# RWKV key norm by a block matrix of ones, with the inverse root taken through Ln and Exp

## The chip, the core and the metric

The kernel runs on one core of a Trainium2 chip. The metric is the device time of one execution in microseconds (us); shown times are medians of several runs. The engines are TensorE (PE, the matrix array, with its weight loads listed as PEld), VectorE (DVE), ScalarE (ACT), GpSimd (POOL) and SyncE (SP, which here only starts weight transfers). They run side by side and wait for one another through semaphores.

## The reference, cut to what matters

The program is two transformer-like blocks over 512 tokens of width 1024, in float32. The change lies in the second block, in the RWKV-7 time mix of 16 heads of 64 channels:

```python
kk = heads(k * k_k)                                   # heads of 64 channels
kk = kk / jnp.maximum(jnp.sqrt(jnp.sum(kk * kk, axis=-1, keepdims=True)), 1e-12)
k = k * (1.0 + (a - 1.0) * k_a)
y = wkv7_scan(r_h, heads(decay), k_h, v_h, -kk, kk * a_h)
mean = jnp.mean(y, axis=-1, keepdims=True)
var = jnp.mean(jnp.square(y - mean), axis=-1, keepdims=True)
y = ((y - mean) * lax.rsqrt(var + GN_EPS)).reshape(B, S, RWKV_DIM)
```

So two inverse roots are needed: one of the sum of squares of the key over each head and token (the key norm), and one of the variance of the output over each head and token (the group norm, "gn" in the code).

## The kernel before, in words

**Layout.** Activations of the second block are kept with channels on the 128 partitions: a tile of 128 channels (two heads) by 512 tokens. Products with large weights are done as three products of rounded halves (`mm3`, L820): each weight piece is split into `hi` by ScalarE (a copy, `stream_more`, L1491) and `lo` by VectorE (a subtraction, `stream_more`, L2096), and 8 x 3 matmuls of 512 columns make one tile of output. Small products (`mm`) are done in full float32.

**The RWKV stage.** It is a loop over four quarters, `for q in range(4)`, in each of the four engine programs (TensorE L1125, ScalarE L1768, VectorE L2442, GpSimd L2024). A quarter is 256 channels, four heads, two tiles (n = 0, 1). Its order on TensorE is: the small decay and `a` products, the projection k1, the projection r0, the sums of squares (`by_head`, L1135), r1, v0 with the product that spreads the key norm over the channels in its middle (`spread`, L1142), the turning of the output of the quarter before (`rwkv_out`, L1145), v1; then transposes of `b_h` and `k_h` ("tb", "tk"), the chunk products ("low", "gram"), and from there a long chain of 64x64 products. The projection k0 of the next quarter is woven into its end.

**The key norm.** ScalarE squares the scaled key into `t1_q` (L1775, L1779). `by_head` (L1044) takes, for each of 4 token tiles and 2 channel tiles, the squares as weights and two columns of ones as the moving operand, which gives 16 sums per token on the partitions. VectorE bounds them below (L2466), ScalarE takes their square root (L1790), VectorE their reciprocal (L2470), and `spread` (L1052) turns them back by 16 products against the identity into two PSUM tiles with channels on the partitions. VectorE multiplies those with the key (L2476).

**The group norm of the quarter before.** It goes through the same place in the order: ScalarE takes the root of 16 words per partition (`root`, L1536, called at L1788), VectorE the reciprocal and the scaling of the output (`norm_scale`, L2422), GpSimd multiplies by the gate and adds a term (`scale_output`, L2017, two instructions at L2021 and L2022), and TensorE waits for that before `rwkv_out` turns the result (L1105). For the last quarter the same stands behind the loop (L1836, L2596, L1346).

**What orders the work.** Each engine runs its program as written, in order. A PSUM bank is taken in turn by each numbered job (`job`, `claim`): a job waits until the job eight places before it has been read. `mix_of` on ScalarE copies a projection out of PSUM twice (L1723, L1724), and `mix_of` on VectorE mixes a token with its predecessor (L2408). `then(...)` waits for the instruction's own completion. ScalarE keeps one set of function tables at a time; where the next function is not in the loaded set, a table load (`ACT_TABLE_LOAD`) stands before it.

Of the kernel before, what the change touches and what calls it, by code (L numbers as in the profile page):

```python
# [36 lines left out]
ALU = mybir.AluOpType  # L37
ACT = mybir.ActivationFunctionType
# [61 lines left out]
def build_program(nc, d, x_saved, fc_saved, out):  # L100

    with ExitStack() as ctx:
# [298 lines left out]
        def job(*key):  # L401
            J[key] = total[0]
            total[0] += 1

        def twice(q, *kinds):
            for kind in kinds:
                for n in range(2):
                    job(q, kind, n)

        for q in range(4):  # L410
            if q == 0:
                job(q, "k", 0)
            twice(q, "decay", "a")
            job(q, "k", 1)
            job(q, "r", 0)
            job(q, "ss")
            job(q, "r", 1)
            twice(q, "kk")
            job(q, "v", 0)
            if q:  # L420
                twice(q - 1, "out")
            job(q, "v", 1)
            twice(q, "tb", "tk", "low")
            for c in range(TT):
                for x in range(2):
                    job(q, "gram", c, x)
            twice(q, "tv")
            for lev, kinds in enumerate((("pa",), ("pa", "pd"), ("pa", "pd"))):
                for g in range(2):
                    for kind in kinds:  # L430
                        job(q, kind, g, lev)
                if lev == 0:
                    job(q, "bonus")
            for g in range(2):
                job(q, "pd", g, 3)
                job(q, "x0", g)
            for g in range(2):
                job(q, "mu", g, 0)
            twice(q, "ta")
            for g in range(2):  # L440
                job(q, "my", g, 0)
            for g in range(2):
                job(q, "mu", g, 1)
            for g in range(2):
                job(q, "my", g, 1)
            for c in range(TT):
                job(q, "w", c)
            for g in range(2):
                for z in range(2):
                    job(q, "e", g, z)  # L450
            job(q, "g", 0)
            twice(q, "s")
            job(q, "g", 1)
            if q < 3:
                job(q + 1, "k", 0)
            twice(q, "y")
            job(q, "st")
# [346 lines left out]
        def _(pe):  # L804
# [4 lines left out]
            def fill(j, ins):  # L809

                ins.then_inc(full[bank_use(j)[0]], 1)
# [313 lines left out]
            for q in range(4):  # L1125
# [6 lines left out]
                to_channels(J[q, "k", 1], h_both)  # L1132
                to_channels(J[q, "r", 0], h_both)
                pe.wait_ge(sem("kk_squares"), 2 * (q + 1))
                by_head(J[q, "ss"], t1_q)  # L1135
                to_channels(J[q, "r", 1], h_both)
                w_v = take_piece()
                claim(pe, J[q, "v", 0])
                some_channels(J[q, "v", 0], w_v, range(3))
                pe.wait_ge(sem("kk_scale"), q + 1)  # L1140
                for n in range(2):
                    spread(J[q, "kk", n], kk_stat, n)  # L1142
                fill(J[q, "v", 0], some_channels(J[q, "v", 0], w_v, range(3, KT)))
                if q:
                    rwkv_out(q - 1)  # L1145
                to_channels(J[q, "v", 1], h_both)
# [318 lines left out]
        def _(act):  # L1465
# [67 lines left out]
            def load_roots():  # L1533
                run(junk_1, eps, ACT.Sqrt)

            def root(name, n, o, i):  # L1536

                act.wait_ge(sem(name + "_ms"), n + 1)
                run(o, i, ACT.Sqrt).then_inc(sem(name + "_root"), 1)

            def attend(name, between=()):
                order = base[name]
# [225 lines left out]
            for q in range(4):  # L1768
# [16 lines left out]
                mix_of(q, "r", 0)  # L1785
                stream_to(J[q, "r", 1])
                if q:
                    root("gn", q - 1, stat[:, 56:72], stat[:, 56:72])  # L1788
                wait_read(act, J[q, "ss"])
                run(kk_stat, kk_stat, ACT.Sqrt).then_inc(sem("kk_root"), 1)  # L1790
                mix_of(q, "r", 1)
                mix_of(q, "v", 0)
                stream_to(J[q, "v", 1])
# [39 lines left out]
                    wait_read(act, J[q, "y", x])  # L1833
                run(sq_q, y_q, ACT.Square).then_inc(sem("gn_squared"), 1)
            act.wait_ge(sem("gates_ready"), 4)
            root("gn", 3, stat[:, 56:72], stat[:, 56:72])  # L1836
            for m, dst in enumerate((xk, xv)):

                for n in range(2):
# [222 lines left out]
        def _(dve):  # L2062
# [359 lines left out]
            def norm_scale(q):  # L2422

                dve.wait_ge(sem("gn_root"), q + 1)
                then(dve.reciprocal(scale, ms))
                tt(by_16(y_q), by_16(y_q), along(scale, DH), ALU.mult).then_inc(sem("y_scaled"), 1)

            def mix_of(q, kind, n):

# [12 lines left out]
            for q in range(4):  # L2442
# [18 lines left out]
                    norm_sums(q - 1)  # L2461
                mix_of(q, "r", 0)
                stream_to(J[q, "r", 1])
                j = J[q, "ss"]
                wait_full(dve, j)
                read(j, ts(kk_stat, ps(j)[:, 0:16], 1e-24, None, ALU.max))  # L2466
                if q:
                    norm_scale(q - 1)
                dve.wait_ge(sem("kk_root"), q + 1)
                dve.reciprocal(kk_stat, kk_stat).then_inc(sem("kk_scale"), 1)  # L2470
                mix_of(q, "r", 1)
                stream_to(J[q, "v", 0])
                for n in range(2):
                    j = J[q, "kk", n]
                    wait_full(dve, j)
                    read(j, stt(kk_q[:, n, :], k_q[:, n, :], params("k_k", 2 * q + n), ps(j), ALU.mult, ALU.mult))  # L2476
                for n in range(2):
                    wait_read(dve, J[q, "kk", n])
                then(stt(k_q, t2_q, 1.0, k_q, ALU.add, ALU.mult))
                then(tt(av_q, kk_q, av_q, ALU.mult))  # L2480
                dve.wait_ge(sem("decays_ready"), q + 1)
# [408 lines left out]
```

## Time and profile before

| what | value |
|---|---|
| median of 3 runs | 1559.76 us (1557.4 to 1564.76) |
| the profiled execution's own time | 1560.56 us |
| its span, first to last instruction | 1558.7 us |
| busy: PE, DVE, ACT, POOL | 97%, 58%, 44%, 8% |
| mean granted TensorE clock | 0.987 of full speed |

The profile shows one execution. In timelines, an entry is: start in us from the span's start, duration in us, engine, line of the kernel, operation, output and input tiles, shape, count of merged instructions (x), and in brackets the idle time of the engine before it with what ended it. "L1476" is the helper through which all of ScalarE's activations go, L807 the one of all small and large matmuls, L817 transposes, and L2084, L2087 and L2091 VectorE's tensor-tensor, scalar-tensor-tensor and tensor-scalar helpers. The quarters q = 0 to 3 of the RWKV stage show their sums of squares at 341, 431, 525 and 619 us. The quarters 1 to 3 repeat one another to within about 0.1 us in the stretch of interest, so the last one, from 604 to 655 us, stands for the three.

### The profile page before, as it was taken

How to read it: one execution, taken by the hardware profiler on the slowest of the kernel's cores; microseconds unless marked ns; L12 is line 12 of the kernel's file. 1: busy time of each engine (PE TensorE's matmuls, PEld its weight loads, DVE VectorE, ACT ScalarE, POOL GpSimd, SP SyncE). 2: the span in 40 equal slices, each digit the busy share in tenths (PEclk: the TensorE clock that was granted, in tenths of full speed). 3: DMA queues.
4: the chain of work that ended last, by engine and by line, in shares of the span. 5: the costliest groups of instructions: out<-in, count | busy, mean ns of one | idle time of the engine just before them, and what ended most of it. 6: DMA issues, size and time to landing. Idle time of an engine off the chain costs nothing.

```text
span 1558.7 us, 31420 instructions
## 1 busy us (share of the span) xinstructions
PE 1508.0 (97%) x13402; PEld 1240.6 (80%) x13402; DVE 901.0 (58%) x1667; ACT 690.8 (44%) x1260; POOL 119.9 (8%) x78
## 2 busy tenths in 40 slices
PE   7999999999999999999999999999999999999998
PEld 5787867778779787888786777888887888888887
DVE  3658455648485674842256996442346777777223
ACT  5543265573352634424235998422235333434122
POOL 0004000002232222421000000000000000000000
PEclk9999989999999999999999999999999999999999
DMA  6322212431020110217121000223332232323231
GB/s 225 108 83 82 82 55 95 156 100 52 17 73 11 55 37 29 56 24 163 55 82 55 2 2 15 96 94 108 106 138 82 94 108 81 109 85 104 89 115 68
DMA packets 110971, 124.27 MB, mean 80 GB/s; under 512 B 21321, under 2 KB 94665, under 8 KB 110449
## 3 DMA queue, kind: packets, MB, share of 16 engines
q1 hardware_dynamic: 107904, 114.85, 23.3%
q10 hardware_dynamic: 2928, 7.41, 1.4%
q8 instruction: 107, 1.75, 0.4%
q14 instruction: 32, 0.25, 0.1%
HBM read 118.04 MB, written 4.21 MB: 78 GB/s over the span
## 4 chain that ended last, share of the span: by engine, by line
PE 81%; DVE 11%; ACT 5%; issue 2%; SPq 1%; DMA 1%; POOL 0%; DVEq 0%; ACTq 0%; POOLq 0%
PE bank L807 77%; PE bank L817 3%; DVE arena L2084 3%; ACT arena L1476 3%; DVE arena L2087 3%; DVE weights_lo L2084 1%; ACT L1476 1%; ACT weights_hi L1476 1%; DVE arena L2259 1%; DVE arena L2091 1%; DMA arena<-in_c_rwkv 1%; DVE extra L2084 0%; DVE arena L2451 0%; SPq L792 0%; DVE arena L2177 0%
## 5 line engine op out<-in xcount | busy, mean ns | idle before, releaser
L1476 ACT ACTIVATE arena<-bank 128x512 f32<-128x512 f32 (+2 forms) x407 | 220.4, 569 | 537.5 <-PE bank L807 486.5
L2084 DVE TENSOR_TENSOR weights_lo<-weights,weights_hi 128x1024 fp32r<-128x1024 f32 (+1 forms) x190 | 239.8, 1262 | 304.1 <-ACT weights_hi L1476 297.4
L807 PE MATMUL bank<-h_hi,weights_hi 128*128 128x512 f32 (+1 forms) x1008 | 401.0, 398 | 3.7 <-DVE weights_lo L2084 1.5
L807 PE MATMUL bank<-h_hi,weights_lo 128*128 128x512 f32 (+1 forms) x1008 | 393.9, 391 | 0.0
L807 PE MATMUL bank<-h_lo,weights_hi 128*128 128x512 f32 (+1 forms) x1008 | 393.8, 391 | 0.0
L807 PE MATMUL bank<-arena 64*64 64x64 f32 (+6 forms) x6978 | 321.1, 249 | 20.0 <-DVE arena L2087 5.9
L807 PEld LDWEIGHTS bank<-arena 64*64 64x64 f32 (+3 forms) x6978 | 257.0, 141 | 75.4 <-issue 57.1
L1476 ACT ACTIVATE weights_hi<-weights 128x1024 fp32r<-128x1024 f32 (+1 forms) x190 | 200.2, 1054 | 173.7 <-PE bank L807 170.9
L807 PEld LDWEIGHTS bank<-h_hi,weights_hi 128*128 128x128 f32 (+1 forms) x1008 | 189.8, 188 | 50.3 <-issue 6.2
L807 PEld LDWEIGHTS bank<-h_hi,weights_lo 128*128 128x128 f32 (+1 forms) x1008 | 189.7, 188 | 40.5
L807 PEld LDWEIGHTS bank<-h_lo,weights_hi 128*128 128x128 f32 (+1 forms) x1008 | 190.1, 189 | 37.5
L1476 ACT ACTIVATE arena<-arena,stat 128x128 f32<-128x128 f32 (+4 forms) x172 | 101.2, 595 | 23.3 <-DVE stat L2177 11.7
L2084 DVE TENSOR_TENSOR arena<-bank,arena 128x512 f32<-128x512 f32 (+3 forms) x120 | 63.8, 572 | 57.9 <-ACT arena L1476 34.6
L817 PE MATMUL bank<-const,arena 128*128 128x128 f32 x552 | 75.9, 286 | 2.6 <-DVE arena L2091 2.5
L817 PEld LDWEIGHTS bank<-const,arena 128*128 128x128 f32 x552 | 63.1, 146 | 12.5 <-issue 6.4
L2177 DVE CUSTOM_DVE_ANT_0 arena<-bank,arena 128x128 f32<-128x128 f32 (+3 forms) x144 | 61.9, 487 | 11.8 <-PE bank L807 6.3
L807 PE MATMUL bank<-weights_hi,act_hi 128*128 128x512 f32 x176 | 68.5, 389 | 0.0
L807 PE MATMUL bank<-weights_lo,act_hi 128*128 128x512 f32 x176 | 68.5, 389 | 0.0
L807 PE MATMUL bank<-weights_hi,act_lo 128*128 128x512 f32 x176 | 68.5, 389 | 0.0
L2087 DVE SCALAR_TENSOR_TENSOR ff_c<-arena,par,ff_c 128x512 f32<-128x512 f32 x88 | 66.2, 752 | 3.1
L2091 DVE TENSOR_SCALAR arena<-arena,stat 128x512 f32<-128x512 f32 (+4 forms) x174 | 60.3, 406 | 1.8
L2092 DVE TENSOR_SCALAR ff_c<-arena,par 128x512 f32<-128x512 f32 x44 | 24.1, 547 | 58.3 <-ACT arena L1476 57.9
(174 smaller groups left out, 1648.7 us busy)
## 6 DMA issues: line engine op xcount, KB each, us to landing
weights<-in_w_in SPq DMA_DIRECT2D x39, 1024.0 KB, 5.3
weights<-in_ffn_up SPq DMA_DIRECT2D x22, 1024.0 KB, 5.1
weights<-in_ffn_down SPq DMA_DIRECT2D x10, 1024.0 KB, 5.0
weights<-in_w_out SPq DMA_DIRECT2D x8, 1024.0 KB, 5.0
weights<-in_w_in SPq DMA_DIRECT2D x16, 256.0 KB, 4.5
weights<-in_w_branch_rwkv SPq DMA_DIRECT2D x4, 1024.0 KB, 5.0
weights<-in_w_branch_nsa SPq DMA_DIRECT2D x4, 1024.0 KB, 5.1
weights<-in_w_in SPq DMA_DIRECT2D x5, 512.0 KB, 3.7
```

Source lines behind the costliest of these rows:

```text
L807: return pe.matmul(o, w, x, start=first, stop=last)
L817: ins = pe.transpose(ps(j)[:, i * P:(i + 1) * P], t, ident)
L1476: return act.activation(o, i, f, **kw)
L2084: return dve.tensor_tensor(o, a, b, op)
L2087: return dve.scalar_tensor_tensor(o, a, s, b, op0, op1)
L2091: return dve.tensor_scalar(o, a, s1, None, op0)
L2092: return dve.tensor_scalar(o, a, s1, s2, op0, op1)
L2177: ins = dve.tensor_tensor_reduce(out=unit(probs, 4 * s + n)[:, 0:w], in0=ps(j)[:, at_:at_ + w], in1=table, scale=1.0, scalar=3.0e38, op0=A ...
L2259: ins = dve.copy_predicated(o, mask[part, part].unsqueeze(1).broadcast_to([DH, 8, DH]), ps(j)[part, :].rearrange("p (m t) -> p m t", t=DH))
```

## The change

The sums of squares become two products, one per channel tile: the 128x128 matrix with ones inside each head's 64x64 block (`head_ones`) is the weight, and the 512 columns of squares are the moving operand. The result is the sum for every channel and token, in two PSUM tiles of 128x512. VectorE bounds both below into `kk_q`; ScalarE takes Ln and then Exp with the scale -0.5, in place, over all 1024 words per partition. VectorE multiplies with the key from memory. `by_head` for the key, `spread` for the key, the reciprocals and the product split in two parts around `spread` are gone. The group norm's root, 16 words, is also done by Ln and Exp and its reciprocal is dropped. On ScalarE the order is: Ln of the group norm, Ln of the key, Exp of the group norm, Exp of the key.

```diff
-            job(q, "ss")
+            twice(q, "ss")
             job(q, "r", 1)
-            twice(q, "kk")
...
-                by_head(J[q, "ss"], t1_q)
+                for n in range(2):
+                    claim(pe, J[q, "ss", n])
+                    fill(J[q, "ss", n], mm(ps(J[q, "ss", n]), head_ones, t1_q[:, n, :]))
                 to_channels(J[q, "r", 1], h_both)
-                w_v = take_piece()
-                claim(pe, J[q, "v", 0])
-                some_channels(J[q, "v", 0], w_v, range(3))
-                pe.wait_ge(sem("kk_scale"), q + 1)
-                for n in range(2):
-                    spread(J[q, "kk", n], kk_stat, n)
-                fill(J[q, "v", 0], some_channels(J[q, "v", 0], w_v, range(3, KT)))
+                to_channels(J[q, "v", 0], h_both)
...
+            def logarithm(x):
+
+                m = mark(run(x, x, ACT.Ln))
+                act.wait_ge(act_step, m)
+
+            def inverse_root(x, name):
+
+                run(x, x, ACT.Exp, scale=-0.5).then_inc(sem(name + "_root"), 1)
...
                 if q:
-                    root("gn", q - 1, stat[:, 56:72], stat[:, 56:72])
-                wait_read(act, J[q, "ss"])
-                run(kk_stat, kk_stat, ACT.Sqrt).then_inc(sem("kk_root"), 1)
+                    act.wait_ge(sem("gn_ms"), q)
+                    logarithm(stat[:, 56:72])
+                for n in range(2):
+                    wait_read(act, J[q, "ss", n])
+                logarithm(kk_q)
+                if q:
+                    inverse_root(stat[:, 56:72], "gn")
+                inverse_root(kk_q, "kk")
...
-            root("gn", 3, stat[:, 56:72], stat[:, 56:72])
+            act.wait_ge(sem("gn_ms"), 4)
+            logarithm(stat[:, 56:72])
+            inverse_root(stat[:, 56:72], "gn")
...
                 dve.wait_ge(sem("gn_root"), q + 1)
-                then(dve.reciprocal(scale, ms))
-                tt(by_16(y_q), by_16(y_q), along(scale, DH), ALU.mult).then_inc(sem("y_scaled"), 1)
+                tt(by_16(y_q), by_16(y_q), along(ms, DH), ALU.mult).then_inc(sem("y_scaled"), 1)
...
-                j = J[q, "ss"]
-                wait_full(dve, j)
-                read(j, ts(kk_stat, ps(j)[:, 0:16], 1e-24, None, ALU.max))
+                for n in range(2):
+                    j = J[q, "ss", n]
+                    wait_full(dve, j)
+                    read(j, ts(kk_q[:, n, :], ps(j), 1e-24, None, ALU.max))
                 if q:
                     norm_scale(q - 1)
                 dve.wait_ge(sem("kk_root"), q + 1)
-                dve.reciprocal(kk_stat, kk_stat).then_inc(sem("kk_scale"), 1)
+                for n in range(2):
+                    ins = stt(kk_q[:, n, :], k_q[:, n, :], params("k_k", 2 * q + n), kk_q[:, n, :], ALU.mult, ALU.mult)
                 mix_of(q, "r", 1)
                 stream_to(J[q, "v", 0])
-                for n in range(2):
-                    j = J[q, "kk", n]
-                    wait_full(dve, j)
-                    read(j, stt(kk_q[:, n, :], k_q[:, n, :], params("k_k", 2 * q + n), ps(j), ALU.mult, ALU.mult))
-                for n in range(2):
-                    wait_read(dve, J[q, "kk", n])
+                then(ins)
                 then(stt(k_q, t2_q, 1.0, k_q, ALU.add, ALU.mult))
```

## Rows read from the trace of the kernel before

**Rows 1.** The page: busy time by engine, then the chain that ended last.
```profile
PE 1508.0 (97%) x13402; PEld 1240.6 (80%) x13402; DVE 901.0 (58%) x1667; ACT 690.8 (44%) x1260; POOL 119.9 (8%) x78
...
PE 81%; DVE 11%; ACT 5%; issue 2%; SPq 1%; DMA 1%; POOL 0%; DVEq 0%; ACTq 0%; POOLq 0%
```

**Rows 2.** Chain of waits, 604 to 655 us: start, duration, what, count.
```profile
626.01 0.22 ACT stat L1476
...
628.51 3.30 DVE weights_lo L2084
...
650.50 0.63 DVE arena L2517
```

**Rows 3.** Timeline of ACT in the last quarter.
```profile
608.48 1.06 ACT L1476 ACTIVATE arena<-extra 128x1024 f32<-128x1024 f32 x1
...
624.71 1.28 ACT L1476 ACT_TABLE_LOAD   x1
626.01 0.21 ACT L1476 ACTIVATE stat<-stat 128x16 f32<-128x16 f32 x1
```

**Rows 4.** Timeline of DVE in the last quarter.
```profile
625.87 0.17 DVE L2091 TENSOR_SCALAR arena<-bank 128x16 f32<-128x16 f32 x1
...
626.54 1.22 DVE L2084 TENSOR_TENSOR extra<-extra,stat 128x1024 f32<-128x1024 f32 x1
...
628.43 3.37 DVE L2084 TENSOR_TENSOR weights_lo<-weights,weights_hi 128x1024 fp32r<-128x1024 f32 x1
631.73 1.39 DVE L2087 SCALAR_TENSOR_TENSOR arena<-arena,par,bank 128x512 f32<-128x512 f32 x2
633.23 1.91 DVE L2087 SCALAR_TENSOR_TENSOR arena<-arena 128x1024 f32<-128x1024 f32 x1
...
644.90 1.28 DVE L2084 TENSOR_TENSOR extra<-bank,arena 128x512 f32<-128x512 f32 x2
```

**Rows 5.** Timeline of POOL: the group norm's two instructions of the last quarter.
```profile
627.91 2.81 POOL L2021 TENSOR_TENSOR extra<-extra,arena 128x1024 f32<-128x1024 f32 x1 [24.70 <-DVE extra L2084]
630.80 3.26 POOL L2022 TENSOR_TENSOR extra<-extra,arena 128x1024 f32<-128x1024 f32 x1
```

**Rows 6.** Timeline of PE in the last quarter.
```profile
618.78 1.84 PE L807 MATMUL bank<-const,arena 128*128 128x2 f32 x16
...
628.28 1.97 PE L807 MATMUL bank<-const,arena 128*64 128x128 f32 x32
...
634.11 1.09 PE L817 MATMUL bank<-const,extra 128*128 128x128 f32 x8 [0.24 <-POOL extra L2022]
...
640.51 1.91 PE L817 MATMUL bank<-const,arena 128*128 128x128 f32 x16
```

**Rows 7.** Timeline of ACT in the first block: Exp, a table load, Ln.
```profile
47.54 1.58 ACT L1476 ACTIVATE arena<-arena 8x512 f32<-8x512 f32 x2
49.14 1.28 ACT L1476 ACT_TABLE_LOAD   x1
50.43 1.58 ACT L1476 ACTIVATE arena<-arena 8x512 f32<-8x512 f32 x2
```

**Rows 8.** Timeline of PE in the first block: full float32 products of 512 columns.
```profile
205.19 1.91 PE L807 MATMUL bank<-arena 128*128 128x512 f32 x2
...
206.04 1.91 PE L807 MATMUL bank<-arena 128*128 128x512 f32 x2
```

**Rows 9.** Busy time and granted clock (PEclk) in two stretches.
```profile
206.00:207.00 1.00, 1.00 (x3) 0.33 (x1) 0.72 (x1) 0.97 (x3) 0.00 (x0) 0.50 0.00 0
696.00:700.00 4.00, 4.00 (x10) 3.13 (x10) 1.22 (x1) 2.60 (x4) 0.31 (x1) 0.50 0.28 55
```

**Rows 10.** Timeline of DVE: a tensor-scalar reading PSUM, in the NSA stage.
```profile
735.97 0.35 DVE L2091 TENSOR_SCALAR arena<-bank,arena 128x124 f32<-128x124 f32 x1
```

**Rows 11.** Timeline of DVE in the first quarter: the step after the key norm.
```profile
353.26 1.23 DVE L2087 SCALAR_TENSOR_TENSOR arena<-arena 128x1024 f32<-128x1024 f32 x1
```

**Rows 12.** Timelines of POOL and PE behind the loop.
```profile
704.66 2.40 POOL L2022 TENSOR_TENSOR extra<-extra,arena 128x1024 f32<-128x1024 f32 x1
...
719.60 1.03 PE L817 MATMUL bank<-const,extra 128*128 128x128 f32 x8
```

More of the change, by code:

```diff
@@ L1534, in load_roots @@
                 run(junk_1, eps, ACT.Sqrt)
-            def root(name, n, o, i):
-                act.wait_ge(sem(name + "_ms"), n + 1)
-                run(o, i, ACT.Sqrt).then_inc(sem(name + "_root"), 1)
+            def logarithm(x):
[3 more added lines that the diff above has]
+                run(x, x, ACT.Exp, scale=-0.5).then_inc(sem(name + "_root"), 1)
             def attend(name, between=()):
```

## The prediction

> **What bounds the kernel now.** I read the page first. TensorE is busy 97% of the span and holds 81% of the chain that ended last [rows 1]. Taken alone this says that every microsecond of TensorE saved is a microsecond of time. The change touches one place in each of four quarters, though, so I then read the chain of waits over one quarter, 604 to 655 us. There it leaves TensorE: from the tables and roots on ScalarE (626.01) it passes to VectorE, through the stalled weight subtraction at 628.51 to the transpose that ends at 651.13 [rows 2]. TensorE is busy then, but with projections that were given to it early. So this stretch is bound by the chain ScalarE, VectorE, with TensorE close behind. One place shows how close: `rwkv_out` at 634.11 waited 0.24 us for GpSimd's second instruction [rows 6], and GpSimd ended at 630.80 + 3.26 = 634.06 [rows 5].
>
> **TensorE's part.** Removed per quarter: the sums by head, 1.84 us, and the spreading, 1.97 us [rows 6], together 3.8. Added: two full-float32 products of 128x128 by 512. The nearest rows are the two products of the first block, each of which appears as two records; the starts 205.19 and 206.04 are 0.85 us apart [rows 8] at a granted clock of 0.50, which is 1.2 GHz [rows 9]. At 2.4 GHz a record is 0.43 us, so four are 1.7 us. The bounds are 1.7 and, at the lower level, 3.4. Before the sums the array has just done the 24 dense matmuls of a projection, so I take 1.7. TensorE wins 2.1 us per quarter (0.4 at the other bound). What is it worth? It comes just ahead of `rwkv_out`, where TensorE already waits for GpSimd, so nothing unless GpSimd comes earlier too.
>
> **ScalarE's part, quarters 1 to 3.** Before: a table load ends at 625.99 and the group norm's root runs at 626.01 for 0.21 [rows 3]; after a reciprocal the scaling on VectorE starts at 626.54 [rows 4]. After the change:
> - Load for Ln, as long as the one before: 625.99. Ln of the group norm, 0.2, is done before the key's sums are there.
> - VectorE's bounding starts at 625.87 as before [rows 4], but reads 128x512 twice instead of 128x16 once (0.17). No row has this shape. From below, 124 columns from PSUM took 0.35 [rows 10]; from above, the scalar-tensor-tensor of 512 with a PSUM operand took 1.39 for two, 0.70 each [rows 4]. I take 0.64, near the upper end because its column count is the same: 1.3 us, done at 627.15.
> - Ln of the key, 1024 words: the square of the same shape took 1.06 [rows 3]; done at 628.2.
> - Exp. Does it need a load? The trace has Exp, then a load, then Ln [rows 7]: the set loaded for Exp doesn't serve Ln. It doesn't show Exp after Ln. Bounds 0 and 1.28; I take 1.28, since a choice of set that was made for the pair would have spared the load seen there. 629.5.
> - Exp of the group norm, 0.2: 629.7. The scaling starts at 629.8 without its reciprocal, 3.2 us later than before. Exp of the key, 1.06, ends at 630.8, just under that scaling (1.14 from start to next start).
>
> The Trainium skill, in "ScalarE: Activation LUTs", section "Table sets: the hidden batching unit", says that Ln followed by Exp costs one load, because one set holds both. By it the Exp's load is gone and the delay is 1.9 instead of 3.2; the load between Exp and Ln speaks against this pair having been served by that set here, and the opposite order is what no run here shows yet.
>
> **VectorE and GpSimd.** The two share something in time. The subtraction at 628.43 took 3.37 us [rows 4] while GpSimd's first instruction, issued at 627.91, lasted to 630.72; GpSimd's second lasted 3.26, and the 128x1024 scalar-tensor-tensor at 633.23 took 1.91 [rows 4, 5] where it takes 1.23 without GpSimd [rows 11]. I read that as taking turns: memory-to-memory instructions of VectorE and those of GpSimd exclude each other, about 2.3 us for each of GpSimd's. The two multiplications with a PSUM operand (1.39, at 631.73) ran beside GpSimd's second instruction at their normal 0.70 each.
> From the start of the scaling to the end of the key update (633.23 + 1.91) it is 8.6 us before. After: scaling 1.14, two key multiplications now from memory 2 x 0.66, one mixing, which is an instruction of the same form, 0.6, the weight subtraction, of the scaling's form, 1.15, GpSimd's two turns 4.6, key update 1.2: 10.0 us. The multiplications lose their cover. Bounds: if they still run beside GpSimd, 8.6 again; if each turn costs a full 2.8, 11. I take 10.0, that is 1.4 more. Dropped reciprocals are counted in these times.
> So the key update ends 3.2 + 1.4 = 4.6 us later. VectorE works without a gap from there to 644.90, the reading of "low" [rows 4], and on to 651, and the chain is on it, so the whole 4.6 is passed on. TensorE: GpSimd ends near 636.8, so `rwkv_out` moves by 2.8, and TensorE, which arrives 2.1 earlier, idles 5 us. v1 then waits for its subtraction (638.6) and ends at 644.1, against 640.5; its results are wanted by VectorE at about 648.9, so this stays covered. 3 x 4.6 = 13.8 us.
>
> **Quarter 0.** No group norm, no GpSimd. The root comes later by the same steps: two longer bounds, Ln, a load, Exp, some 4.5 us. Before, VectorE then waited for r1 and the spread product, and the key update started at 353.26 [rows 11]. After, the root is there at 351.0, two multiplications 352.4, mixing 353.0, subtraction 354.4 (ScalarE's half of it, delayed behind Exp, is ready at 353.2): the update starts 1.2 us late. Bounds 0 and 2.5.
>
> **Behind the loop.** The last group norm needs two loads and one more activation, up to 2.8 us. GpSimd was done at 704.66 + 2.40 = 707.06 and TensorE came for it at 719.60 without a wait [rows 12]: hidden, 12 us of cover.
>
> **Sum.** 13.8 + 1.2 = 15.0. The profiled execution, 1560.56, becomes 1575.6 (span 1573.7); it lay 0.8 above the median of the runs, so I forecast a median of 1575.
>
> **Rivals.**
> - A, the forecast: 1575, chance 0.55, its own range 1571 to 1579.
> - B, one set serves Ln and Exp: 1.28 us less in all four quarters, 4.6 to 3.3, and nothing in quarter 0: 3 x 3.3 = 10, so 1570. For it: the loads between Exp and Ln are the only evidence, of one order. Chance 0.12. It is what the rule of the Trainium skill's page "ScalarE: Activation LUTs" would give.
> - C, faster: TensorE is the bound after all. Its place is the stretch from the sums to `rwkv_out`; its price is 2.1 us a quarter, 8.4 in all: 1551. For it: 97% busy, 81% of the chain [rows 1]. It decides if the group norm's scaling isn't delayed by more than TensorE's idle, that is if Ln and Exp of the key, the load and the bounds fit in under a microsecond; the durations above forbid that. Chance 0.08.
> - D, the delay is mostly taken up: VectorE's order after the key update has slack that the trace shows as work, and the multiplications run beside GpSimd. Then only 1 to 1.5 us per quarter remain: 1564. Against it: no idle of VectorE from 626 to 651. Chance 0.15.
> - E, the clock: after TensorE's idle of 5 us the granted clock may be 0.50, as in the stretch 696 to 700 [rows 9], which followed short idles of TensorE. 4 us at half speed cost 2.1 us. v1 has some 3 us of room; if low and gram products are caught too, 2 to 3 us more per quarter: 1583. Chance 0.10.
>
> **Chances.** A measurement of this kernel can tell about 0.5%, 7.8 us. Faster by more: C, 0.08. Within: most of D and the low edge of B, 0.14. Slower: the rest, 0.78. The range 1562 to 1583 leaves out C and the far half of E.
>
> **What would show it.** Four table loads per quarter instead of three, the new one between the key's Ln and its Exp; the scaling of the group norm about 3 us after the place where it was; `rwkv_out` with an idle of about 5 us before it, ended by GpSimd; the sums' four records at 0.43 us pitch; the quarters 1 to 3 longer by 4.6 us each, quarter 0 by 1.2. It is wrong if `rwkv_out` waits less than 1 us, if Exp has no load, or if the quarters grow by less than 2 us though that wait is there.

## The result and the profile after

The changed kernel took 1582.24 us (median of 6 runs, 1577.95 to 1585.51) against 1559.66 us for the kernel before: a ratio of 1.0138, 95% interval 1.0115 to 1.0161. It is slower by 1.4%. Run again beside other kernels on another chip it gave 1577.59 us (1570.14 to 1580.52), ratio 1.0104 (1.0047 to 1.0162). The profiled execution spans 1580.3 us, 21.6 more than before.

The page of the changed kernel answers to [rows 1]: busy time, then the chain that ended last.

```profile
span 1580.3 us, 31074 instructions
...
PE 1512.0 (96%) x13226; PEld 1240.3 (78%) x13226; DVE 908.6 (57%) x1663; ACT 706.6 (45%) x1274; POOL 118.7 (8%) x78
...
PE 80%; DVE 11%; ACT 5%; issue 2%; SPq 1%; DMA 1%; POOL 0%; DVEq 0%; ACTq 0%; POOLq 0%
```

The shares barely move. TensorE has 176 instructions fewer and is busy 4 us longer; its mean granted clock is 0.978 against 0.987 before. The place of the loss is seen in the timelines. Here is quarter 1, which lies where the last quarter of [rows 3 to 6] lies in its own order; its first sigmoid (the four 128x512 activations of ScalarE) starts at 423.80, and at 423.35 before.

ScalarE's timeline, quarter 1 of the changed kernel (answers to [rows 3]):

```profile
437.67 1.28 ACT L1471 ACT_TABLE_LOAD   x1
438.96 0.22 ACT L1471 ACTIVATE stat<-stat 128x16 f32<-128x16 f32 x1
440.23 1.06 ACT L1471 ACTIVATE arena<-arena 128x1024 f32<-128x1024 f32 x1 [1.04 <-DVE arena L2097]
441.30 1.28 ACT L1471 ACT_TABLE_LOAD   x1
442.60 0.21 ACT L1471 ACTIVATE stat<-stat 128x16 f32<-128x16 f32 x1
442.72 1.05 ACT L1471 ACTIVATE arena<-arena 128x1024 f32<-128x1024 f32 x1
```

The order of the change is there: load, Ln of 16 words, a wait of 1.04 us for VectorE's bound, Ln of 1024 words, a second load, the two Exps. The rule of the Trainium skill that was weighed in the prediction ("ScalarE: Activation LUTs", "Table sets: the hidden batching unit") says one load for Ln and Exp; the trace doesn't agree, the second load stands at 441.30, and the kernel has 38 loads instead of 32.

VectorE's timeline in the same quarter (answers to [rows 4]):

```profile
438.83 1.28 DVE L2097 TENSOR_SCALAR arena<-bank 128x512 f32<-128x512 f32 x2
442.84 1.23 DVE L2090 TENSOR_TENSOR extra<-extra,stat 128x1024 f32<-128x1024 f32 x1 [2.73 <-ACT stat L1471]
443.99 6.25 DVE L2093 SCALAR_TENSOR_TENSOR arena<-arena,par 128x512 f32<-128x512 f32 x3
450.17 1.21 DVE L2090 TENSOR_TENSOR weights_lo<-weights,weights_hi 128x1024 fp32r<-128x1024 f32 x1
451.30 1.21 DVE L2093 SCALAR_TENSOR_TENSOR arena<-arena 128x1024 f32<-128x1024 f32 x1
```

VectorE stands 2.73 us where it waited 0.22 before. Then three multiplications, the two of the key and the mixing of r1, take 6.25 us together. In quarter 0, without GpSimd, the same three took 2.08:

```profile
350.83 2.08 DVE L2093 SCALAR_TENSOR_TENSOR arena<-arena,par 128x512 f32<-128x512 f32 x3 [4.84 <-ACT arena L1471]
```

GpSimd's timeline (answers to [rows 5]):

```profile
444.21 2.73 POOL L2027 TENSOR_TENSOR extra<-extra,arena 128x1024 f32<-128x1024 f32 x1 [28.05 <-DVE extra L2090]
447.02 2.67 POOL L2028 TENSOR_TENSOR extra<-extra,arena 128x1024 f32<-128x1024 f32 x1
```

TensorE's timeline (answers to [rows 6]); its first line is the four records of the block products:

```profile
431.74 1.88 PE L806 MATMUL bank<-arena,const 128*128 128x512 f32 x4
...
449.75 1.97 PE L816 MATMUL bank<-const,extra 128*128 128x128 f32 x8 [5.00 <-POOL extra L2028]
451.43 0.80 PE L806 MATMUL bank<-h_hi,weights_hi 128*128 128x512 f32 x1
```

TensorE waits 5.00 us for GpSimd before the turning, where it waited 0.24 [rows 6]. Then its granted clock falls, as [rows 9] showed elsewhere. Granted clock (the value before the last two) by stretch, in quarter 1 of the changed kernel:

```profile
446.00:450.00 4.00, 0.25 (x1) 0.26 (x2) 4.00 (x2) 1.78 (x3) 3.61 (x2) 0.81 0.00 0
450.00:454.00 4.00, 4.00 (x14) 3.42 (x14) 3.93 (x5) 1.19 (x2) 0.00 (x0) 0.50 0.00 0
...
466.00:470.00 4.00, 2.61 (x64) 2.47 (x64) 3.08 (x6) 0.91 (x2) 2.98 (x4) 0.87 0.02 4
470.00:474.00 4.00, 4.00 (x26) 3.87 (x25) 0.98 (x3) 1.54 (x2) 2.50 (x3) 0.50 0.00 0
474.00:478.00 4.00, 4.00 (x81) 4.00 (x80) 3.61 (x4) 0.60 (x1) 2.33 (x2) 0.50 0.02 4
478.00:482.00 4.00, 4.00 (x124) 4.00 (x122) 2.63 (x4) 1.19 (x2) 0.00 (x0) 0.85 0.00 0
```

There are two stretches at 1.2 GHz. One begins in the last part of the idle of 5 us and goes on through a part of v1, to about 455. The other lies from about 469 to 479, in the first products of powers, after idles of 1.39 and 0.37 us; it is called the late stretch below. In the kernel before, 474 to 478 had 1.00.

From one first sigmoid to the next, the profiled executions give:

| | quarter 0 | quarter 1 | quarter 2 | quarter 3 to the last turning |
|---|---|---|---|---|
| before | 92.8 | 94.3 | 93.2 | 108.8 |
| after | 94.9 | 102.6 | 101.9 | 112.8 |
| difference | +2.1 | +8.3 | +8.7 | +4.0 |
| late stretch at half clock, after | no | yes | yes | no |

The sum is 23.1; the second block began 1.65 us earlier in this execution (328.88 against 330.53), which leaves 21.5 of the 21.6.

### The profile page after: what moved, and what is told of

It reads as the page before. It is cut to its first block, busy times and chain, and to the rows that moved or that the text cites. A ratio compares the mean times of both kernels' runs of the same rounds, so it can differ in the third digit from the quotient of the medians.

```text
span 1580.3 us, 31074 instructions
## 1 busy us (share of the span) xinstructions
PE 1512.0 (96%) x13226; PEld 1240.3 (78%) x13226; DVE 908.6 (57%) x1663; ACT 706.6 (45%) x1274; POOL 118.7 (8%) x78
## 4 chain that ended last, share of the span: by engine, by line
PE 80%; DVE 11%; ACT 5%; issue 2%; SPq 1%; DMA 1%; POOL 0%; DVEq 0%; ACTq 0%; POOLq 0%
PE bank L806 76%; PE bank L816 3%; ACT arena L1471 3%; DVE arena L2093 3%; DVE arena L2090 3%; DVE weights_lo L2090 1%; DVE arena L2097 1%; ACT L1471 1%; ACT weights_hi L1471 1%; DVE arena L2265 1%; DMA arena<-in_c_rwkv 1%; DVE extra L2090 0%; SPq L791 0%; DVE arena L2456 0%; DVE arena L2183 0%
## 5 line engine op out<-in xcount | busy, mean ns | idle before, releaser
L2090 DVE TENSOR_TENSOR weights_lo<-weights,weights_hi 128x1024 fp32r<-128x1024 f32 (+1 forms) x190 | 233.3, 1228 | 300.1 <-ACT weights_hi L1471 293.3
L806 PE MATMUL bank<-arena 64*64 64x64 f32 (+6 forms) x6978 | 326.6, 252 | 19.5 <-DVE arena L2093 5.9
L806 PEld LDWEIGHTS bank<-arena 64*64 64x64 f32 (+3 forms) x6978 | 262.4, 144 | 74.3 <-issue 57.7
L2093 DVE SCALAR_TENSOR_TENSOR arena<-arena,par 128x512 f32<-128x512 f32 x43 | 43.3, 1038 | 42.3 <-ACT arena L1471 42.3
```

The source lines that it names most:

```text
L806: return pe.matmul(o, w, x, start=first, stop=last)
L2090: return dve.tensor_tensor(o, a, b, op)
L2093: return dve.scalar_tensor_tensor(o, a, s, b, op0, op1)
```

## The experiments

Theory: the cost is (1) the later roots, which hold up VectorE, (2) the key's multiplications, which take turns with GpSimd, and (3) half-clock stretches of TensorE that come with the new idles. Rivals: the products or the table loads as such, or TensorE's idle time itself. Ratios are to the kernel before, run beside each; the changed kernel itself gave 1.0138 and 1.0104, so gains against it are known to about 0.3% only. "Key update" below is the end of VectorE's 128x1024 scalar-tensor-tensor, in quarter 1, from that quarter's first sigmoid: 24.3 us before, 28.7 after (+4.4).

**Delay alone, in the kernel before.**

```diff
+                run(stat[:, 220:221], eps, ACT.Ln)
+                run(stat[:, 221:222], eps, ACT.Exp)
                 if q:
                     root("gn", q - 1, stat[:, 56:72], stat[:, 56:72])
```

> The kernel before, with two one-word activations (Ln, then Exp, results unused) on ScalarE ahead of the two roots in every quarter: two more table loads, 2 x 1.28 plus 2 x 0.2, some 3.0 us later for both roots; TensorE's and VectorE's work stay those of before. Theory (the change costs by its later root, and by what TensorE's longer wait does to the clock): 3 x 3.0 = 9 us more from the delay alone, and up to 4 us more per quarter from the clock, so 1569 to 1580. Rival (the cost lies in the new products and the multiplications from memory): 1560 to 1562, since ScalarE is idle over half the time.

Measured 1571.82 us, ratio 1.0083 (1.0056 to 1.0109): 13 us for three loads in a row instead of one, with all other work unchanged. In the chain of waits of this kernel the three loads stand one behind the other, then the same steps as in [rows 2]:

```profile
439.11 1.28 ACT L1476
440.41 0.20 ACT stat L1476
440.61 1.28 ACT L1476
...
442.12 1.28 ACT L1476
443.41 0.22 ACT stat L1476
443.66 0.26 DVE stat L2427
443.95 1.23 DVE extra L2086
```

The key update is 3.0 us late and the quarters are 3.2, 2.7 and 3.7 us longer. So a delay at this place is passed on nearly whole, though ScalarE is busy 44% of the time. The rival that the products are the cost isn't needed for this part.

**No table loads, in the kernel after.** Square stands in the place of Ln, so this kernel leaves out the norms.

```diff
-                m = mark(run(x, x, ACT.Ln))
+                m = mark(run(x, x, ACT.Square))
```

> The kernel after, with Square in the place of Ln in both inverse roots (so the norms are not computed): the same number and size of activations, without the two table loads per quarter. Theory: both roots 2 x 1.28 = 2.6 us earlier in quarters 1 to 3, so 7.7 us less from that, and TensorE waits 2.4 instead of 5.0 us at the turning of the output, so some of the half-clock time goes too: 1566 to 1574. Rival that the cost isn't in the tables: 1580 to 1583.

Measured 1570.70 us, ratio 1.0071 (1.0039 to 1.0102). My number for the delay was too large: the group norm's scaling starts 1.27 us earlier than after, not 2.6, because the first load ran while ScalarE waited for the bound anyway (the wait grows from 1.04 to 2.47 us). The key update is at 27.5 (+3.2). In quarter 0 both loads had stood in the way: there the key update comes 2.5 us earlier (23.8 against 26.3) and the quarter is 2.6 shorter (92.3). The delays give 3 x 1.27 + 2.5 = 6.3 us; the ratio lies 5 to 10 us below the two of the change. The profiled execution had one late stretch, in quarter 2, instead of two.

**The turning behind v1, in the kernel after.**

```diff
-                if q:
-                    rwkv_out(q - 1)
                 to_channels(J[q, "v", 1], h_both)
+                if q:
+                    rwkv_out(q - 1)
```

> The kernel after, with the turning of the quarter's output moved behind the projection v1 on TensorE and ScalarE: TensorE works on v1 while GpSimd finishes, so the idle of 5 us is used; VectorE's and ScalarE's chain to the roots is as it was. Theory: VectorE's delay (4.4 us per quarter) stays, but TensorE's clock does not fall at v1, and the second stretch at half clock (3 to 4 us in quarters 1 and 2) goes or moves: 1573 to 1578. Rival (TensorE's idle itself is the cost, 5 us per quarter): 1567. Rival (clock plays no part): 1582.

Measured 1579.03 us, ratio 1.0125 (1.0095 to 1.0154): no gain that can be told from the change. The idle only moved, and grew:

```profile
453.03 0.80 PE L806 MATMUL bank<-h_hi,weights_hi 128*128 128x512 f32 x1 [6.68 <-DVE weights_lo L2090]
```

v1 needs its `lo` half, which VectorE subtracts behind the three multiplications. TensorE is held by VectorE twice over at this place. The edit didn't take the idle away and the clock still fell at v1, so the expectation failed and the rival that TensorE's idle is by itself the cost wasn't tested here; the comparison of quarters at the end of this section does that.

**Filler while TensorE waits.** `FILL` is 20; the products' results are overwritten.

```diff
+                    claim(pe, J[q - 1, "out", 0])
+                    for m in range(FILL):
+                        mm(ps(J[q - 1, "out", 0]), h_hi[:, m % KT, 0:P], h_hi[:, m % KT, :])
                     rwkv_out(q - 1)
```

> The kernel after, with 20 unused 512-column products (4.5 us) on TensorE just ahead of its wait for GpSimd in quarters 1 to 3. Theory (the granted clock falls because TensorE stands idle there, and the late stretch at half clock in quarters 1 and 2 follows from it): v1 at full speed, 3 to 8 us less in all: 1574 to 1579, though the kernel does more. Rival (the clock plays no part in the time): 1582 or some tenths more.

Measured 1579.89 us, ratio 1.0133 (1.0103 to 1.0164). TensorE did 4.5 us more in each of quarters 1 to 3, and no time was lost. That bounds the worth of what the change saves on TensorE: nothing. The idle before the turning is 0.60 and 0.59 more before v1, and v1 ran at full clock in all three quarters (granted clock 1.00 where it was 0.50):

```profile
449.00:453.00 4.00, 3.40 (x19) 2.60 (x18) 4.00 (x3) 1.26 (x3) 3.14 (x2) 1.00 0.00 0
453.00:457.00 4.00, 3.41 (x17) 2.68 (x16) 3.93 (x4) 1.05 (x2) 0.00 (x0) 1.00 0.02 4
```

So the stretch at v1 follows TensorE's idle, and it is covered: removing it gained nothing measurable. The late stretch was still there in quarter 1, and a short one of some 3.4 us in quarter 2.

**A second filler**, five products ahead of the first product of powers, on top of the first.

```diff
                 for g in range(2):
+                    if g == 0:
+                        claim(pe, J[q, "pa", g, 0])
+                        for m in range(5):
+                            mm(ps(J[q, "pa", g, 0]), h_hi[:, m, 0:P], h_hi[:, m, :])
                     pe.wait_ge(sem("powers_turned"), 6 * q + g + 1)
```

> The kernel after with the 20 unused products ahead of the turning, and five more (1.1 us) in every quarter ahead of the first product of powers, where TensorE waits 1.4 us for a transpose of VectorE. With the first filler alone the half-clock stretch at v1 was gone in all three quarters and the one some 45 us into the quarter was there in one of three. Theory (that late stretch follows TensorE's short idles before the power products, and costs about 4 us each time because there the chain is on TensorE): it goes in all quarters, 3 to 8 us less than the change, 13 to 18 above before. Rival (the late stretch has another cause, or costs nothing): as with one filler, 20 to 22 above before.

Measured 1579.86 us, ratio 1.0111 (1.0074 to 1.0148), not told apart from one filler. Quarters 1, 2 and 3 each still had a fall of the clock of some 3.4 us (0.57 over 4 us); in quarter 2 it began at about 564.4, after an idle of 2.45 us and ahead of the second filler. The idle that was filled went from 1.39 to 0.23 us, and the first product of powers started 43.3 us into quarters 1 and 3, against 43.2 in the change, so this filler cost the chain at most 0.1. The expectation failed: the falls were shorter than the 10 us of the change, but neither gone nor seen in the median, and they can't be put down to the one idle that was filled.

**The key norm kept in PSUM, in the kernel after.**

```diff
-                    read(j, ts(kk_q[:, n, :], ps(j), 1e-24, None, ALU.max))
+                    ts(ps(j), ps(j), 1e-24, None, ALU.max).then_inc(sem("kk_bound"), 1)
...
-                logarithm(kk_q)
+                for n in range(2):
+                    m = mark(run(ps(J[q, "ss", n]), ps(J[q, "ss", n]), ACT.Ln))
+                act.wait_ge(act_step, m)
...
-                    ins = stt(kk_q[:, n, :], k_q[:, n, :], params("k_k", 2 * q + n), kk_q[:, n, :], ALU.mult, ALU.mult)
+                    read(j, stt(kk_q[:, n, :], k_q[:, n, :], params("k_k", 2 * q + n), ps(j), ALU.mult, ALU.mult))
```

> The kernel after, with the key norm kept in PSUM: the bound, Ln and Exp work in place in the two PSUM tiles, and the two multiplications read PSUM, as they did in the kernel before. Theory (VectorE's instructions that read two tensors from memory and GpSimd's take turns, those with a PSUM operand don't): the two multiplications run beside GpSimd's first instruction, so the key update comes 1.2 us earlier than after in quarters 1 to 3, against it 0.2 us for ScalarE's split instructions: 3 us less than the change in all, 17 to 19 us above the kernel before, less if a stretch at half clock goes with it. Rival (the turns are no rule of the operand's place): no gain, 22 above before.

Measured 1569.21 us, ratio 1.0047 (1.0026 to 1.0069). VectorE's timeline in quarter 1:

```profile
443.15 1.23 DVE L2092 TENSOR_TENSOR extra<-extra,stat 128x1024 f32<-128x1024 f32 x1 [2.73 <-ACT stat L1471]
444.30 1.40 DVE L2095 SCALAR_TENSOR_TENSOR arena<-arena,par,bank 128x512 f32<-128x512 f32 x2
445.61 1.82 DVE L2095 SCALAR_TENSOR_TENSOR arena<-arena,par 128x512 f32<-128x512 f32 x1
447.36 3.36 DVE L2092 TENSOR_TENSOR weights_lo<-weights,weights_hi 128x1024 fp32r<-128x1024 f32 x1
```

With a PSUM operand the two multiplications take 1.40 beside GpSimd's first instruction (444.52 to 446.88); the mixing, all from memory, ends 0.55 after GpSimd's, and the subtraction 1.1 us after GpSimd's second. The order of turns is as predicted, and the key update is at 27.7, 1.0 us earlier than after, where 1.0 was expected. The time fell by more, about 9 to 14 us of ratio against 3: the profiled execution again had fewer late stretches (none in quarter 1, one in quarter 2), though whether the edit makes them rarer isn't shown.

**The group norm by Sqrt again, in the kernel after.**

```diff
-                    logarithm(stat[:, 56:72])
+                    run(stat[:, 56:72], stat[:, 56:72], ACT.Sqrt).then_inc(sem("gn_root"), 1)
...
-                if q:
-                    inverse_root(stat[:, 56:72], "gn")
```

> The kernel after, with the group norm's root taken by Sqrt and reciprocal again, ahead of the key's Ln: three table loads in a row of work instead of two, but GpSimd starts as early as before the change, and TensorE's wait for it goes. The key's root is 0.1 to 0.2 us later than in the change. Theory (a good part of the cost is that the group norm's root waits behind the key's bound and Ln, so that GpSimd's turns fall after the roots and TensorE idles): the key update some 2 us late instead of 4.4, less half-clock time: 1565 to 1571. Rival (the number of table loads sets the cost): 1.3 us per quarter more than the change, 24 to 26 above before.

Measured 1571.25 us, ratio 1.0059 (1.0031 to 1.0088), with one table load more than the change in each of quarters 1 to 3. The scaling starts 0.8 us later than before instead of 3.4, GpSimd works while the key's root is made, and the key update is at 26.9 (+2.6). This fells the rival of the number of loads: it counts where the load stands, and whether something else is made to wait with it.

**Both together**: the edits of the last two diffs in the changed kernel.

> The kernel after with the key norm kept in PSUM and the group norm's root by Sqrt and reciprocal ahead of it: the block matrix of ones stays, the two causes of delay behind the roots go. Theory: GpSimd's turns fall while the key's root is being made, the multiplications read PSUM, and the key update comes 0.5 to 1 us later than before the change instead of 4.4: 2 to 5 us above the kernel before. Rival (three table loads and the whole-width activations cost their own time): 8 to 10 above, as with Sqrt alone.

Measured 1564.58 us, ratio 1.0033 (1.0011 to 1.0054): key update at 25.5 (+1.2), some 5 us left of 22 (2 to 8 by the interval) with the block matrix of ones still in place. Not all of it is the operand's place: ahead of the key's Ln, ScalarE has one wait here and two with Sqrt alone. Here the load for Ln followed the group norm's Sqrt after 0.02 us, there it stood 1.01 us, and the key's Exp starts 19.1 us into the quarter instead of 20.1. The profiled execution was the longest of ten (1570.54), with late stretches in quarters 1 and 2.

**The group norm early, in the kernel before** (sums after the first weight subtraction, Ln and Exp ahead of the decays' Exp, the scaling before r0 is mixed).

```diff
+                if q:
+                    act.wait_ge(sem("gn_ms"), q)
+                    m = mark(run(stat[:, 56:72], stat[:, 56:72], ACT.Ln))
+                    act.wait_ge(act_step, m)
+                    run(stat[:, 56:72], stat[:, 56:72], ACT.Exp, scale=-0.5).then_inc(sem("gn_root"), 1)
                 act.wait_ge(sem("decay_sums"), q + 1)
```

> The kernel before (key norm by Sqrt, small sums and spreading product), with only the group norm of the quarter before changed: its sums right after the first weight subtraction of the quarter, its root by Ln and Exp ahead of the decays' Exp on ScalarE (one more table load there, since the Exp's is needed anyway), and its scaling while VectorE waits for r0. Theory (what bounds this stretch is the chain from the roots through VectorE's and GpSimd's turns, so taking the scaling and GpSimd's two instructions out of it pays more than a load costs): ScalarE 1.5 us later at the key's root, VectorE free of 1.2 us of scaling and about 3 us of turns: 2.5 us less per quarter, 1549 to 1553. Rival (each table load costs its full time, and nothing is won on an engine that is 58% busy): 1562 to 1565.

Measured 1568.95 us, ratio 1.0044 (1.0026 to 1.0063): slower, so the expectation failed. GpSimd's turns didn't go, they moved onto the mixing of r0 (2.48 instead of 0.75 us), which is ahead of the key's bound, and TensorE waited 2.9 us for the next `lo` half:

```profile
631.02 2.48 DVE L2090 SCALAR_TENSOR_TENSOR arena<-arena,par 128x512 f32<-128x512 f32 x1 [3.08 <-ACT arena L1476]
```

**The bonus operand later, in the kernel before** (two multiplications moved behind the transposes of the first powers, the bonus sums behind the next product).

```diff
-                for n in range(2):
-                    stt(t1_q[:, n, :], r_q[:, n, :], params("r_k", 2 * q + n), k_q[:, n, :], ALU.mult, ALU.mult)
...
                 for g in range(2):
                     turn_power(g, 0)
+                    stt(t1_q[:, g, :], r_q[:, g, :], params("r_k", 2 * q + g), k_q[:, g, :], ALU.mult, ALU.mult)
```

> The kernel before with two instructions of VectorE (the operand of the bonus sums, 1.3 us) moved from ahead of the mixing of v0 into the waits between the transposes of the first power products, and the bonus sums on TensorE moved behind the first products of the next level. Theory (from the key update to the first power products VectorE is what bounds every quarter): 1.0 to 1.3 us less in each of four quarters, 1554 to 1556 against 1559, ratio 0.997. Rival (TensorE, 97% busy, is the bound and its order only moves): no change.

Measured 1560.02 us, ratio 0.9995 (0.9973 to 1.0017): no change. In the last quarter VectorE reached the first transpose of powers 1.3 us earlier, as expected, but its later steps among the power products gave part of that back (about 0.7 us were left at the first product of `v_mid`). "VectorE bounds the quarter" holds up to the first power products; what is won there isn't won whole behind them.

**That and the block product in PSUM with Sqrt, in one**: this edit on top of the kernel that holds both.

> The kept block product in PSUM with the group norm by Sqrt, and the late bonus operand, in one kernel. Theory: the two add up: 2 to 5 above for the one, 4 to 5 below for the other: level with the kernel before, ratio 0.998 to 1.001. Rival (what TensorE saves, 2 us per quarter, can be had once VectorE's chain is shorter): 0.993 to 0.996.

Measured 1564.90 us, ratio 1.0022 (1.0002 to 1.0042): a little above the 0.998 to 1.001 expected, and no gain that can be told over the kernel without the late bonus operand. The rival, that TensorE's 2 us per quarter can be had once VectorE is shorter, has no support. No version beat the kernel before.

**The changed kernel once more.**

> The changed kernel once more, beside the others of this call: 1.013 to 1.015 of the kernel before, as it was.

Measured 1577.59 us, ratio 1.0104 (1.0047 to 1.0162), somewhat below the first. Its profiled execution spans 1573.1 us and has no late stretch in quarter 2, which took 97.3 us instead of 101.9. Bonus sums of that quarter on TensorE, here and in the first profile of the same kernel:

```profile
568.75 1.15 PE L806 MATMUL bank<-arena 64*64 64x64 f32 x32 [0.37 <-DVE arena L2519]
569.83 1.95 PE L806 MATMUL bank<-const,arena 128*128 128x2 f32 x16
```

```profile
571.12 1.81 PE L806 MATMUL bank<-arena 64*64 64x64 f32 x32 [0.37 <-DVE arena L2519]
572.86 3.57 PE L806 MATMUL bank<-const,arena 128*128 128x2 f32 x16
```

The same program, the same idle in front (0.37), and 1.95 or 3.57 us. That isolates the late stretch: 4.6 us for a quarter with it against one without. The two profiles' spans differ by 7.2 us, and quarters 1 (2.7) and 2 (4.6) are the whole of it.

**Quarter 2 across the runs.** The traces settle the rival of TensorE's idle. Times in us, of quarter 2 in each profiled execution: the key update, TensorE's idle up to v1, and the rest from the key update to the next quarter's first sigmoid.

| kernel | key update | idle | rest | late stretch |
|---|---|---|---|---|
| before | 24.3 | 0.2 | 68.85 | no |
| both, with the late bonus operand | 25.5 | 2.5 | 68.57 | no |
| group norm by Sqrt | 26.9 | 3.4 | 68.57 | no |
| delay alone | 27.3 | 2.6 | 68.55 | no |
| changed kernel, second profile | 28.7 | 5.0 | 68.56 | no |
| both | 25.5 | 2.5 | 73.21 | yes |
| no table loads | 27.5 | 3.8 | 73.21 | yes |
| in PSUM | 27.7 | 4.7 | 73.22 | yes |
| changed kernel, first profile | 28.7 | 5.0 | 73.19 | yes |

The rest is the same for idles of 2.5 and of 5.0 us, so the quarter follows the key update one for one and the idle by itself costs nothing. The late stretch (about 10 us at half clock in these four) adds 4.6 to 4.7 each time. The two fillers, the turning behind v1 and the early group norm, which have other or shorter falls of the clock, lie between (69.06 to 70.70); the late bonus operand alone, which has another order of work, has 67.87.

## Why the prediction came out as it did

The direction, the place and the mechanism of the delay were right; the size of the change was 22.6 us where 15 were forecast, and the time lies just inside the upper end of the range. That it lies inside is partly luck: 0.8 us are left to 1583, and in the profiled execution the second block began 1.65 us earlier, which no term forecast. The second profile of the same kernel spans 1573.1 us, where the forecast was 1573.7: with one short late stretch in place of two long ones the sum comes out, helped by two errors that nearly cancel, the earlier start (1.6) and a longer quarter 0 (2.3 instead of 1.2).

- **TensorE's part.** Four records at 1.88 us in all, 1.32 from the first to the next product's start and 0.4 more before the pitch is regular; 1.7 was taken. That the saving is worth nothing: right, and the filler of 4.5 us bears it out.
- **ScalarE's part.** The bound was taken as 1.3 and is 1.28; Ln 1.06; a load before Exp, yes. The scaling starts 19.04 us after the first sigmoid instead of 15.69: 3.35 late, 3.2 predicted. Right. Rival B, one set for both, is out.
- **VectorE and GpSimd.** From the scaling's start to the end of the key update 9.67 us, 10.0 predicted, 8.61 before: 1.1 more, 1.4 predicted. In sum 4.4 against 4.6. Right.
- **TensorE's idle** of 5 us before the turning: 5.00. v1 at half clock, covered by its slack: shown by the filler.
- **Quarter 0.** 1.2 predicted; the quarter grew by 2.1 and the key update came 2.35 late. The step that failed is "the root is there at 351.0" by a load that runs ahead: there is no Ln of the group norm in this quarter, and the first load itself waited for VectorE (2.53 us idle, then the load at 346.07) and was not hidden. The root came at 350.80, or 352.4 when the 1.65 us of the earlier start are added back: 1.4 after the forecast, about one load. With one wait in front of Ln instead of two (the norm kept in PSUM) the load did run ahead, and this quarter's key update came 1.3 us earlier.
- **Behind the loop.** Hidden, as predicted: the last turning came without a wait, and quarter 3 is 4.0 longer, which the delay alone accounts for.
- **The clock.** This is the term of the sum that was missing. I counted half-clock time at v1 only, found it covered, and put anything further into rival E at 0.10. E's time of 1583 came close to true, though not in the low and gram products that it named: the loss lies behind them, in the first products of powers. Measured: quarters 1 and 2 grew by 8.3 and 8.7 instead of 4.6, and the second profile of the same kernel puts the difference on the late stretch, 4.6 us in quarter 2. Forecast 15.0, plus 0.9 in quarter 0, minus 0.6 for three delays of 4.4 instead of 4.6, plus some 8 for two late stretches, minus the 1.65 of the earlier start is 21.7, against 21.6. So A and E were not alternatives: both happened in one execution. Whether the idles that A predicts make the late stretch likelier is not shown. The profiled executions of the experiments differ in it as well, and this can be why some gained more than their delays; the medians can't be split that way.

Open: what decides whether the late stretch comes. The two idles directly in front of it, 1.39 and 0.37 us, are the same in executions of the changed kernel with and without it, a filler in one of them didn't settle it, and it moves from execution to execution. The two profiles of quarter 2 aren't alike in all that goes before, though: the fall at v1 began 24.5 us into the quarter in the first and 23.0 in the second, and an idle of 0.64 us some 3 us ahead of the first products of powers is in the second alone. The kernel before has its own: its quarter 1 shows 0.69 in 462 to 466, after an idle of 2.15 us, and its executions range from 1556.97 us at a mean granted clock of 0.993 to 1570.74 at 0.983. Also open is how the 4.7 us of difference between the two measurements of the changed kernel divide between chips and chance.

## What to carry to other kernels

Before pricing a saving on the engine that is 97% busy, look whether it already waits for something in that stretch: here 2 us of TensorE per quarter were worth nothing, and 1.28 us of a table load on an engine that is 44% busy were passed on nearly whole. Check every moved or widened VectorE instruction against what GpSimd runs at that moment: an operand in PSUM and one in memory are different prices. And where a change makes new idles on TensorE, put the clock into the sum, not only into a rival.

## What the runs showed of the hardware

- VectorE's scalar-tensor-tensor and tensor-tensor instructions with all operands in memory took turns with GpSimd's, one instruction at a time: three of them, 2.08 us alone, took 6.25 with GpSimd's two between them (each of the two that met one ended 0.55 us after it); with a PSUM operand two took 1.40, as in quarter 0 before, where GpSimd does nothing. I had inferred this from [rows 4, 5], and it held at each place where the two met.
- Ln followed by Exp cost two table loads, in every quarter. A load followed the previous activation without a gap (441.30 after one ending at 441.29) and the next began 0.02 us after its end, so 1.28 us is its whole price here.
- Whether a load runs ahead of a wait in front of its activation differed with the waits. With one wait it did, in quarter 0 before (first two rows, the load 0.02 us after the activation ahead of it) and wherever the norm was kept in PSUM. With two waits, for the two tiles, it did not: it stood 2.53 us in quarter 0 of the changed kernel (third row) and 1.01 in quarter 1 with the group norm by Sqrt. Why isn't shown.

```profile
345.19 1.28 ACT L1476 ACT_TABLE_LOAD   x1
346.55 0.21 ACT L1476 ACTIVATE arena<-arena 128x16 f32<-128x16 f32 x1
```

```profile
346.07 1.28 ACT L1471 ACT_TABLE_LOAD   x1 [2.53 <-DVE arena L2097]
```

- In an idle of 5.00 us TensorE's granted clock fell to 0.50 and stayed there for some 5.5 us of the work behind it; with dense products in the idle the clock stayed at 1.00. The same program, with the same short idles directly in front, can run its next small products at 1.00 or at 0.50, which is worth 4.6 us in a chain of them.
